# Forget decays by a scan in falling token order, one more stream place early, and one more group by seven products

### What does this kernel compute?

```python
def swiglu(x, w_gate, w_up, w_down):
    return (jax.nn.silu(x @ w_gate) * (x @ w_up)) @ w_down

# one layer: x is (1, 512, 1024), D_FF = 2816
x = layer_norm(ALPHA * x + 0.5 * swiglu(x, ffn1...), ln1)
x = layer_norm(ALPHA * x + hybrid_mixer(x, ...), ln2)
x = layer_norm(ALPHA * x + memory_cross_attention(x, mem, ...), ln3)
x = layer_norm(ALPHA * x + 0.5 * swiglu(x, ffn2...), ln4)

# in hybrid_mixer: z = x @ w_in, split into q_s, k_s, v_s, q_f, k_f, v_f, f_l, g
def forgetting_attention(q, k, v, f_logit):          # 8 heads of 64
    c = cumsum(log_sigmoid(f_logit), axis=1)         # f_logit = f_l + b_forget
    s = q @ k.T * d ** -0.5 + c[query] - c[key]      # key position <= query position
    return softmax(s) @ v
merged = gates[:, :, 0] * (o_s @ w_branch_swa) + gates[:, :, 1] * (o_f @ w_branch_fox)
return merged @ w_out
```

### What was edited?

Three things change together. The plain part of the first FFN falls from four chunks to two, and the two others become group 1 of the seven-product scheme. The decays are made with the heads on 8 partitions: each core's tokens stand in falling order within their chunks, so that a running sum along the free dimension (`tensor_tensor_scan` on VectorE) is the sum over later tokens; the fold matmuls, the triangular matrix, its load and its eight matmuls go. The forget weights have their low part at column 32 and zeros between. The place `q`, which the matrix held, becomes the fifth place of the stream, and the later places up to unit 15 move back by one; from unit 16 on the list is as before. The host turns each core's rows back.

```diff
-PLAIN = 8
+PLAIN = 4
...
-    order = [("P", 0, j) for j in range(PLAIN)]
+    order = [("P", 0, j) for j in range(PLAIN)] + G(FIRST, *ORDER)
...
-STREAM_PLACES = ("r0 r1 r2 raw p v lo1 lo2 hi2 lo0 hi0 r0 r1 r2 raw q v lo1 lo2 xh0 hi2 lo0 hi0 r0 r1 r2 raw xh8 kf v h lo1 lo2 xl8"
+STREAM_PLACES = ("r0 r1 r2 raw q p v lo1 lo2 hi2 lo0 hi0 r0 r1 r2 raw v lo1 lo2 xh0 hi2 lo0 hi0 r0 r1 r2 raw xh8 kf v h lo1 lo2 xl8 p"
...
                 elif name == "q":
-                    sp.wait_ge(f_products, 3)
+                    sp.wait_ge(first_squares, TB)
+                    sp.wait_ge(unit_used, U_MK)
...
-            pool.wait_ge(first_squares, TB)
-            pool.dma_start(later[:, :, :], t["later"].rearrange("(b p) j -> p b j", p=P)).then_inc(later_in, 16)
...
-            pe.wait_ge(f_out, 1)
-            pe.wait_ge(tables_in, 16 * len(TABLES))
-            for b in range(TB):
-                mm = pe.matmul(bank(5)[:, FOX_HEADS * b:FOX_HEADS * (b + 1)], f_rows[:, b * P:(b + 1) * P], fold[:, 0, :],
-                               start=True, stop=True)
-            mm.then_inc(f_products, 1)
-
...
-            pe.wait_ge(ls_made, 3)
-            pe.wait_ge(later_in, 16)
-            for b in range(TB):
-                pe.matmul(bank(4)[0:FOX_HEADS, :], ls_hi[:, b, :], later[:, b, :], start=b == 0, stop=False)
-                mm = pe.matmul(bank(4)[0:FOX_HEADS, :], ls_lo[:, b, :], later[:, b, :], start=False, stop=b == TB - 1)
-            mm.then_inc(f_products, 1)
...
+            nc.scalar.activation(f_value[:, :], bank(4)[F_LOW:F_COLUMNS, :], ACT.Identity, bias=b_forget[:, 0, :]).then_inc(f_out, 1)
...
+            dve.wait_ge(f_out, 1)
+            step(nc.vector.tensor_tensor(f_gate[:, :], bank(4)[0:FOX_HEADS, :], f_value[:, :], ALU.add))
+            nc.vector.scalar_tensor_tensor(out=f_value[:, :], in0=f_gate[:, :], scalar=-1.0, in1=f_gate[:, :], op0=ALU.mult,
                                            op1=ALU.max).then_inc(f_abs, 1)
...
+            nc.vector.scalar_tensor_tensor(out=f_gate[:, :], in0=f_gate[:, :], scalar=0.0, in1=f_value[:, :], op0=ALU.min,
                                            op1=ALU.subtract).then_inc(ls_made, 1)
...
+            dve.wait_ge(ls_made, 1)
+            nc.vector.memset(f_value[:, 0:1], 0.0).then_inc(ls_made, 1)
+            nc.vector.tensor_tensor_scan(f_value[:, 1:SEQ], f_gate[:, 0:SEQ - 1], f_gate[:, 0:SEQ - 1], 0.0, ALU.add,
+                                         ALU.bypass).then_inc(ls_made, 1)
             split_to(U["fox_k1"])
...
-    position = np.concatenate([CHUNK * c + np.arange(CHUNK) for c in chunks])
+    position = np.concatenate([CHUNK * c + np.arange(CHUNK)[::-1] for c in chunks])
```

More of the change, by code:

```diff
@@ L125 @@
     W_UNITS += _count
+F_LOW = 32
+F_COLUMNS = F_LOW + FOX_HEADS
 SPLIT_NAMES = ("fox_k0", "swa_kv", "fox_k1", "fox_v0", "fox_v1", "mem_v0", "mem_v1", "mem_v2", "mem_v3")
@@ L132 @@
           "xh8")
-STREAM_PLACES = ("r0 r1 r2 raw p v lo1 lo2 hi2 lo0 hi0 r0 r1 r2 raw q v lo1 lo2 xh0 hi2 lo0 hi0 r0 r1 r2 raw xh8 kf v h lo1 lo2 xl8"
-                 " p hi2 lo0 hi0 q xl0 r0 r1 r2 raw xh8 kf v h lo1 km lo2 b8 hi1 xh0 xl8 p hi2 lo0 hi0 q xl0 r0 r1 r2 raw kf v h lo1 km").split()
+STREAM_PLACES = ("r0 r1 r2 raw q p v lo1 lo2 hi2 lo0 hi0 r0 r1 r2 raw v lo1 lo2 xh0 hi2 lo0 hi0 r0 r1 r2 raw xh8 kf v h lo1 lo2 xl8 p"
+                 " hi2 lo0 hi0 q xl0 r0 r1 r2 raw xh8 kf v h lo1 km lo2 b8 hi1 xh0 xl8 p hi2 lo0 hi0 q xl0 r0 r1 r2 raw kf v h lo1 km").split()
 AFTER_MERGE = STREAM_PLACES.index("q", STREAM_PLACES.index("q") + 1)
@@ L203 @@
 S_GATE, S_WINDOW, SELECTS = PAIRS, PAIRS + 4, PAIRS + 5
-TABLES = ("gate_rows", "angles", "sinks", "fold", "b_forget", "w_forget")
+TABLES = ("gate_rows", "angles", "sinks", "b_forget", "w_forget")
 def slot(n):
-    return n % SHORT_RING
+    return (n + 2) % SHORT_RING
 def slot_user(n):
@@ L360, in program @@
         own_q = place("own_q", [P, 2, HALF], F32, z_a + 12288)
-        f_rows = place("f_rows", [2 * FOX_HEADS, SEQ], F32, z_r + 24576)
+        f_value = place("f_value", [FOX_HEADS, SEQ], F32, z_r + 24576)
+        f_gate = place("f_gate", [FOX_HEADS, SEQ], F32, z_k)
         qf_blocks = place("qf_blocks", [P, PAIRS, P], F32, z_r + 26624)
@@ L374, in program @@
         prob_fT = place("prob_fT", [P, 2, TB, P], F32, z_q)
-        later = place("later", [P, TB, SEQ], F32R, z_q)
         gates = place("gates", [CHUNK, 2 * D], F32, z_xl)
@@ L389, in program @@
         for name, shape in (("gate_rows", [P, 1, HALF]), ("angles", [P, 2, HD // 2]),
-                            ("sinks", [P, 1, PAIRS]), ("fold", [2 * FOX_HEADS, 1, FOX_HEADS]), ("b_forget", [P, 1, FOX_HEADS]),
+                            ("sinks", [P, 1, PAIRS]), ("b_forget", [FOX_HEADS, 1, 1]),
                             ("w_forget", [P, KC, FOX_HEADS])):
@@ L396, in program @@
             z += (size + 31) // 32 * 32
-        gate_rows, angles, sinks, fold, b_forget, w_forget = tables.values()
+        gate_rows, angles, sinks, b_forget, w_forget = tables.values()
         bias_rows = place("bias_rows", [P, SEQ], F32R, z_r + 30720)
-        decay_hi = place("decay_hi", [FOX_HEADS, SEQ], F32R, z_r + 24576)
-        decay_lo = place("decay_lo", [FOX_HEADS, SEQ], F32R, z_k)
+        decay_hi = place("decay_hi", [FOX_HEADS, SEQ], F32R, z_k)
+        decay_lo = place("decay_lo", [FOX_HEADS, SEQ], F32R, z_r + 24576)
         selects = place("selects", [P, SELECTS, P], F32R, z)
         z += 4 * SELECTS * P
-        wf_pair = place("wf_pair", [P, KC, 2 * FOX_HEADS], F32R, z)
-        z += 4 * KC * 2 * FOX_HEADS
+        wf_pair = place("wf_pair", [P, KC, F_COLUMNS], F32R, z_k + 2048)
         assert z <= z_h + 8192
[L406 to L409, removed]
         top_s, ntop_s, sum_s, esink, inv_s = (place(f"{name}_s", [P, PAIRS], F32) for name in ("top", "ntop", "sum", "esink", "inv"))
@@ L446, in program @@
                                                                                      "decay_lo_made"))
-        tables_in, later_in, blocks_zero = sem("tables_in"), sem("later_in"), sem("blocks_zero")
+        tables_in, blocks_zero = sem("tables_in"), sem("blocks_zero")
         x_pair_made, wf_hi, wf_lo = sem("x_pair_made"), sem("wf_hi"), sem("wf_lo")
@@ L632, in ffn_units @@
                     load(n0 + m, plain[m])
+                for name in BLOCKS:
+                    block(FIRST, name)
                 down_rows(0, 0)
                 down_sum(0, 0)
-                for name in BLOCKS:
-                    block(FIRST, name)
+                block(FIRST + 1, "11")
                 down_sum(1, 0)
                 down_rows(1, 0)
+                for name in ("12", "22", "21"):
+                    block(FIRST + 1, name)
                 for d in range(1, QUADS):
@@ L775, in down_sum_21 @@
                 pool.dma_start(down_part(1), t_2[:, :, :], accum_op=ALU.add).then_inc(sum_made[3], 16)
[L777 to L780, removed]
             def weight_sums(f):
-                for d in range(1, QUADS):
-                    down_sum_21(f, d - 1)
+                for d in range(QUADS):
+                    if d:
+                        down_sum_21(f, d - 1)
                     gate_sums(f, 2 * d + 1)
@@ L813, in _ @@
                                         base=-CHUNK * g, pattern=[[-1, CHUNK]], channel_multiplier=1).then_inc(consts, 1)
-            gate_sums(0, FIRST)
-            down_sums_0(0)
-            gate_sum_21(0, FIRST)
             weight_sums(0)
@@ L907, in corners_free @@
                     if q == 0:
-                        pe.wait_ge(*((silu_done, hidden_count(f, g - 2) + 2) if g > FIRST + 1 else (h_full, hidden_count(f, 1) + 1)))
+                        pe.wait_ge(*((silu_done, hidden_count(f, g - 2) + 2) if g > FIRST + 1 else (h_full, hidden_count(f, FIRST - 1) + 1)))
                     elif q == 1:
-                        pe.wait_ge(*((corner, k - 2) if g > FIRST else (h_full, hidden_count(f, 1) + 2)))
+                        pe.wait_ge(*((corner, k - 2) if g > FIRST else (h_full, hidden_count(f, FIRST - 1) + 2)))
                     elif q == 4:
@@ L1038, in ffn @@
                 first_units()
-                for chunk in (2, 3):
-                    gate_up(chunk % 2, n0 + 2 * chunk, chunk)
                 for kind, g, q in SEQUENCE:
@@ L1152, in _ @@
             for k in range(KC):
-                pe.matmul(bank(4)[0:2 * FOX_HEADS, :], wf_pair[:, k, :], xT_hi[:, k, :], start=k == 0, stop=False)
-                mm = pe.matmul(bank(4)[0:2 * FOX_HEADS, :], wf_pair[:, k, :], xT_lo[:, k, :], start=False, stop=k == KC - 1)
+                pe.matmul(bank(4)[0:F_COLUMNS, :], wf_pair[:, k, :], xT_hi[:, k, :], start=k == 0, stop=False)
+                mm = pe.matmul(bank(4)[0:F_COLUMNS, :], wf_pair[:, k, :], xT_lo[:, k, :], start=False, stop=k == KC - 1)
             mm.then_inc(f_products, 1)
@@ L1525, in part_high @@
                     if q in (0, 1, 6):
```

(76 more changed lines are left out.)

### What did one profiled run look like?

One profiled execution on the slowest core, in us unless ns is written; L12 is line 12 of the kernel. 1 busy time (PEld: TensorE's weight loads), 2 busy tenths in 40 slices (PEclk: granted clock), 3 DMA queues, 4 the chain that ended last, 5 costly groups with the idle time before them and its releaser, 6 DMA issues.

```text
span 599.7 us, 9016 instructions; the slowest of 8 cores (596.5 to 599.7 us)
## 1 busy us (share of the span) xinstructions
PE 585.0 (98%) x3626; PEld 463.2 (77%) x3626; DVE 375.9 (63%) x474; ACT 260.9 (43%) x376; POOL 106.9 (18%) x87
## 2 busy tenths in 40 slices
PE   7999999999999999999999999999999999999994
PEld 6988999999999999999998899767465655533451
DVE  3685997899799979997989795253116452120004
ACT  4634645455546544654565373355227233221100
POOL 1052430622152224322510220000000000000001
PEclk9999999999999999999999999999999999999998
DMA  7999847975798579747996199993799999999993
GB/s 242 266 281 226 234 102 225 246 180 131 225 241 193 125 242 234 189 108 256 223 233 221 55 299 326 350 316 143 220 339 339 343 336 343 337 342 340 327 342 92
DMA packets 34105, 147.08 MB, mean 245 GB/s; under 512 B 3808, under 2 KB 3824, under 8 KB 24976
## 3 DMA queue, kind: packets, MB, share of 16 engines
q1 hardware_dynamic: 24688, 119.95, 60.3%
q0 software_dynamic: 8832, 24.46, 21.1%
q10 hardware_dynamic: 544, 2.10, 0.9%
HBM read 126.31 MB, written 0.26 MB: 211 GB/s over the span
## 4 chain that ended last, share of the span: by engine, by line
PE 89%; DMA 8%; DVE 1%; ACT 1%; issue 0%; SPq 0%; DVEq 0%; POOL 0%; ACTq 0%; POOLq 0%
PE bank L940 30%; PE bank L866 10%; PE bank L859 10%; PE bank L860 9%; PE bank L861 9%; PE bank L1082 8%; DMA w_raw_km<-in_stream 6%; PE bank L1399 4%; DMA raw<-in_ffn_plain 2%; DMA bias<-in_ln_b 1%; PE bank L1269 1%; PE bank L1363 1%; PE bank L885 1%; PE bank L1248 1%; PE bank L995 1%; PE bank L999 0%
## 5 line engine op out<-in xcount | busy, mean ns | idle before, releaser
L1852 DVE TENSOR_TENSOR ring_lo<-raw,ring_hi 128x1024 fp32r<-128x1024 f32 x60 | 88.9, 1483 | 27.9 <-ACT ring_hi L1461 27.6
L1461 ACT ACTIVATE ring_hi<-raw 128x1024 fp32r<-128x1024 f32 x60 | 63.5, 1058 | 45.9 <-DMA raw<-in_ffn_groups 19.3
L940 PE MATMUL bank<-xT_hi,ring_lo 128*128 128x256 f32 x288 | 81.5, 283 | 0.0
L940 PE MATMUL bank<-xT_lo,ring_hi 128*128 128x256 f32 x288 | 81.5, 283 | 0.0
L940 PE MATMUL bank<-xT_hi,ring_hi 128*128 128x256 f32 x288 | 81.4, 283 | 0.0
L940 PE MATMUL bank<-x_s,ring_hi 128*128 128x256 f32 x432 | 78.4, 283 | 0.0
L940 PEld LDWEIGHTS bank<-x_s,ring_hi 128*128 128x128 f32 x432 | 68.3, 192 | 1.1
L940 PE MATMUL bank<-x_s,ring_lo 128*128 128x256 f32 x216 | 61.1, 283 | 0.0
L940 PEld LDWEIGHTS bank<-xT_lo,ring_hi 128*128 128x128 f32 x288 | 55.3, 192 | 0.4
L940 PEld LDWEIGHTS bank<-xT_hi,ring_hi 128*128 128x128 f32 x288 | 55.3, 192 | 0.4
L940 PEld LDWEIGHTS bank<-xT_hi,ring_lo 128*128 128x128 f32 x288 | 55.3, 192 | 0.0
(11 more groups left out here) (395 smaller groups left out, 1273.3 us busy)
## 6 DMA issues: line engine op xcount, KB each, us to landing
raw<-in_ffn_groups SPq DMA_DIRECT2D x36, 512.0 KB, 7.0
w_raw_r<-in_stream SPq DMA_DIRECT2D x15, 1024.0 KB, 15.1
w_raw_lo<-in_stream SPq DMA_DIRECT2D x13, 1024.0 KB, 15.1
wd<-in_ffn_w_down SPq DMA_DIRECT2D x10, 1024.0 KB, 8.4
w_raw_hi<-in_stream SPq DMA_DIRECT2D x9, 1024.0 KB, 17.9
t<-in_ffn_w_down SPq DMA_DIRECT2D x10, 512.0 KB, 9.4
w_raw_raw<-in_stream SPq DMA_DIRECT2D x5, 1024.0 KB, 11.9
w_raw_v<-in_stream SPq DMA_DIRECT2D x5, 1024.0 KB, 12.7
```

The costliest lines, as they stand in the source:

```text
L940: mm = pe.matmul(dst, a[:, k, cols], b[:, k, :], start=fresh, stop=True, skip_group_check=True)
L1461: nc.scalar.activation(dst, src, copy).then_inc(unit_hi, 1)
L1852: nc.vector.tensor_tensor(dst, src, hi.bitcast(F32), ALU.subtract).then_inc(done, 1)
```

### How fast was the old version?

| | before |
|---|---|
| median of 2 runs | 600.31 us (600.2 to 600.43) |
| profiled execution, its time and its span | 601.6 us, 599.7 us |
| PE, DVE, ACT busy | 98%, 63%, 43% |
| q1 (the loads) packets' time, share of 16 engines | 60.3% |
| TensorE clock granted, mean of the cores | 0.996 to 0.998 |
| DMA, 0 to 20 us, 20 to 40 us | 260, 277 GB/s |
| DMA, 405 to 420 us, 420 to 435 us | 143, 224 GB/s |
| DMA, 420 to 422 us | 0 GB/s |
| DMA, 450 to 500 us, 500 to 580 us | 339, 339 GB/s |
| DMA, 580 to 600 us | 147 GB/s |

### What did the forecast say?

The prediction took the weight stream, not TensorE, to bound the end: +3.1 (one more unit) + 4.3 (idle gap) - 3.0 (TensorE earlier in the mixer) = +4.4, forecast 604.4 us, range 600.3 to 607.5.

### Faster or slower?

Run time went up by 5.2%.

| | before | after |
|---|---|---|
| median of the runs (8 before, 9 after) | 601.04 us | 632.01 us |
| ratio to the kernel before, 95% interval | | 1.0518 [1.0499, 1.0537] |
| span of the slowest core in the profile | 599.7 us | 630.9 us |
| PE, DVE, ACT busy | 98%, 63%, 43% | 94%, 60%, 42% |
| TensorE clock granted, mean of the cores | 0.996 to 0.998 | 0.971 to 0.979 |

The change costs 31 us, where 4 were forecast. The ratio is of fast runs alone: one of the nine took 697.13 us, with four cores at a granted clock of 0.81 to 0.85, and is left out of it. The page after, second part: the span in 40 slices of 15.8 us, busy tenths of TensorE and tenths of its full clock.

A forecast was written before the change was run, and what follows sets the result against it.

The forecast's parts named there:

- the second group by seven products: In the first FFN: 96 wide matmuls, 21.8 us, become 168 narrow ones, 20.1 us, so TensorE gets shorter.
- the forget chain: In the mixer: 2.9 us of matmuls leave TensorE; the chain ahead of the second key unit's split costs 1.5 us waiting.
- the list of places: In the weight stream: one more unit, 3.1 us, behind the queue's idle point, and a 4.3 us gap before unit 26.
- the stream sets the end: At the kernel's end: the weight stream, not TensorE, is the bound; its last transfer, released at 554.56, takes 33.31 us.

### Why was the prediction wrong?

It foretold 604.4 us, range 600.3 to 607.5; the kernel takes 1.0518 times the time before, 632 us. (Its terms add up to +4.4, which on 600.3 makes 604.7 and not 604.4; the slip changes nothing.) The direction was right and the size was not. Two of its three terms had the wrong sign: the second group by seven products, put down as a gain of 1.7 us, lost 17 us alone, and the forget chain, put down as a gain of 1.4, lost 3. The third, the list of places, came out. The main cause of the 31 us is the first.

**The second group by seven products: the step that failed.** The prediction counted matmuls: 96 wide ones of 0.227 us against 168 narrow ones of 0.120 us, a gain of 1.7 us. It put the waits and the clock at nothing, as if everything a product needs would be there. In fact the first FFN lost 18.4 us by the beginning of group 3 (median of eight cores, 85.8 to 104.1 us; group 1 is the new one), and the new first FFN by itself, in the kernel before, made that kernel 2.8% slower (interval 2.5 to 3.2%, 17 us). With the first FFN put back and all else changed, the ratio was 1.018, so by difference it costs 20 us. This is the main cause of the outcome.

Why it loses so much: two groups of seven products now follow each other with nothing between them. Until now eight plain units stood ahead of the first group, and work on the down weights between the others. ScalarE and VectorE convert weights five units ahead, each in its program's order. Group 2's blocks of weights can be fetched only when group 1 frees one of four slots (first at 41.9 us); its first unit's block lands at 49.5 and its second unit's at 62.3. Both engines stand waiting for each in turn. Behind the first stands, on VectorE, an operand that group 1's own fifth product needs; behind the second stand a bank eviction and a sum that its sixth product needs. TensorE waited 5.7 and 8.1 us for these (4.0 to 6.7 and 7.0 to 9.2 over the cores), in front of group 1's products, and then ran at its lower clock, with starts 0.21 us apart in place of 0.12; for the 24 and 96 matmuls behind the waits that is 2.2 and 2.6 us. The test: only the order of the instructions on these two engines was changed, so that group 1's own work goes first, with every load as it was. The loss in the first FFN fell by 9.9 us, the granted clock from 45 to 75 us was 0.89 to 1.00 over the cores in place of 0.66 to 0.89, and the ratio fell from 1.052 to 1.034. So the order on these two engines is shown to be over half of the loss. With the 1.5 MB of down weights also moved ahead of the blocks, into 19 us in which the queue issued nothing, another 4.7 us came back, and the ratio was 1.027.

The Trainium skill, "PSUM — Partial Sum Buffer", section "Engine vs sequencer instructions", says that the queues of ScalarE and VectorE are strictly first in, first out. By that rule ready work behind a waiting instruction stays where it is, and the trace agrees: the fifth product had ended by 58.5 us, and its eviction started at 63.37, behind the conversion of 62.41.

Transfers alone were the first explanation, and it fell, with the order of the instructions as in the change: with group 2's blocks cut to 64 KB each and the down weights out of their way, only 7.0 of the 18.4 us came back. The two levers on the loads hide each other (5.5 and 5.9 us alone, 7.0 together). In the run with both, the operand of group 1's fifth product still stood behind group 2's first unit, and TensorE waited 4.5 to 7.7 us for it over the cores.

**The forget chain: the wait foreseen, its size wrong, the clock left out, and so the sign wrong.** Matmuls of 2.9 us leave TensorE, and the prediction charged 1.5 us of waiting against them, a gain of 1.4. The scan with its chain, alone in the kernel before, made it 0.5% slower (interval 0.3 to 0.7%, 3.0 us). TensorE waited 3.9 us for the low part of the second key unit, which VectorE splits only after the scan, and its next 14 matmuls took 5.9 us, not 3.2: 2.7 us of clock. Together that is 6.6 against the 2.9 that left, 3.7 lost; over the cores the stage takes 28.0 us (median), where it took 24.2. The chain was longer than thought: the steps after the absolute value took 411.4 - 407.5 = 3.9 us in two table loads and two activations, and 0.68, 1.21 us in the minimum and the scan. The matmuls that left had filled that very wait. With the split put ahead of the chain this stage took 21.5 us: the wait and the low clock are gone, and it is 2.7 us shorter than before the change, about what the matmuls that left had taken.

**The list of places: right.** This is the order in which the weight stream of the later stages fills its buffers. The prediction had one unit of the stream (3.1 us) more behind the queue's last idle time, and a gap of 4.3 us ahead of unit 26: 7.4 us. With the old FFN and the scan, the new list and the old differ by 7.9 us, give or take 3.8, and the trace of the changed kernel shows the queue empty from about 475.5 to 479.5 us, at 0 GB/s. Moving the place `q` to an early unit brought no gain that the runs show, and took a buffer from the middle, where the queue then ran dry.

**That the stream sets the end: right.** The queue of the stream is filled at the end in both kernels (33.31 and 30.78 us from release to landing). But it was taken to mean that delays of TensorE are small change. They are not: the stream's places are freed by TensorE, and what the first FFN loses moves nearly the whole stream: with the new first FFN alone, group 3 began 19.2 us late and the kernel ended 17.0 us late.

What stays open: with both mends group 3 still begins 3.7 us later than before, though the products ahead of it are 1.7 us shorter by the prediction's count. Waits for the conversions of weights (2.2 us on the slowest core) are part of it, and so is a wait in front of group 1's second product (1.7 us there; 2.3 in the kernel of the change) for the hidden part of the second plain chunk. It stands on VectorE behind an operand of group 1's sixth product; no run changed this order. Nor did any run fetch the block of group 2's second unit ahead of the three others, behind which it stands in the queue. Single parts measured alone add up to 3.0 + 7.9 + 16.9 = 27.8 of 31.1 us; their intervals allow for the rest, and no run tells whether there is more.

### What carries over to other kernels?

When a plan takes work out from between two users of the same few buffers, don't count the work saved: write down, for each engine, the order of its instructions across the seam, and look whether anything the first user still needs stands behind something that can't start before that user is done. A look-ahead of a fixed number of units is safe only while the buffers of those units are free by then. And a matmul taken out of a stretch where TensorE waits anyway saves nothing, and its idle time may cost the clock besides.

### What did the runs show of the hardware?

- A subtraction on VectorE of 128x1024 elements takes 1.22 us, but 2.40 when it starts (63.49 us) while GpSimd's sum of the same size runs (62.45 to 64.81), and 3.37 in the kernel with small blocks and early down weights (52.13 to 55.50, GpSimd 51.29 to 54.41). Both end 1.1 us after GpSimd's, as if VectorE didn't slow down but waited. The Trainium skill, "Trainium Architecture — The Big Picture", section "What this means for kernel authors", calls the port pair that the two share an exclusive lock; by that rule the later one loses the overlap and not a share of the speed, and these rows agree.
- The clock is not restored by the first matmuls: after 8.1 us of idle time, 96 matmuls took 14.08 us, 2.6 us over the 11.5 that they take at full clock.
- The scan of 8 x 511 elements took 1.21 us, where an operation on two operands of 8 x 512 took 0.68.
